# Row sums of the last norm on VectorE, and repeated products behind the last four gathers

## The edit

VectorE makes the squares of the last rows and their sums as one `scalar_tensor_tensor`, where ScalarE made them with `Square`. Behind the products of gathers 28, 29 and 30 TensorE makes five products of the identity with 256 columns of constants, into a bank that nothing reads afterwards, and behind those of gather 31 four.

```diff
-            sp.wait_ge(S("z"), 3)
+            sp.wait_ge(S("z"), 2)
...
             load_sqrt()
-            act.wait_ge(S("z"), 2)
-            act.activation(z_sq, z_rows, ACT.Square, accum_out=z_ssq).then_inc(S("norm_sq"), 1)
             act.wait_ge(S("norm_ssq"), 5)
...
-            dve.tensor_tensor(z_rows, z_rows, x_rows, ALU.add).then_inc(S("z"), 1)
+            own.after(dve.tensor_tensor(z_rows, z_rows, x_rows, ALU.add))
+            dve.scalar_tensor_tensor(z_sq, z_rows, 1.0, z_rows, ALU.mult, ALU.mult, accum_out=z_ssq).then_inc(S("norm_sq"), 1)
             dve.wait_ge(S("norm_std"), 5)
...
                 m.then_inc(S("uv_used"), 1)
+                if i >= GATHERS - 4:
+                    keep_busy(1, 5 if i < GATHERS - 1 else 4)
```

## The program it belongs to

```python
def peer_ffn(u, w_q, sub_keys, expert_u, expert_v):
    ...
        ue = jnp.take(expert_u, expert, axis=0)
        ve = jnp.take(expert_v, expert, axis=0)
        h = jax.nn.gelu(jnp.einsum('thkd,td->thk', ue, xc).astype(F32), approximate=False)
        return jnp.einsum('thk,thkd->td', (gate * h).astype(xc.dtype), ve)
...
    x = x + gt_ffn[:, None, :] * peer_ffn(u, peer_w_q[l], peer_sub_keys[l], peer_u[l], peer_v[l])
    return rmsnorm_2(x, final_g)
```

## Where the time went without the edit

| what | value |
| --- | --- |
| time, median of 3 runs (lowest to highest) | 671.87 us (669.84 to 672.23) |
| the profiled execution's own time | 674.66 us |
| its span on the slowest core (core 4) | 672.9 us |
| spans of the eight cores | 656.6 to 672.9 us |
| TensorE / VectorE / ScalarE / GpSimd busy, of the span | 84% / 64% / 46% / 15% |
| TensorE clock granted, mean on core 4 | 0.889 |
| the 32 gathers' products (L2391), busy | 34.4 us |
| idle time of TensorE ahead of them | 72.0 us |

### Profiler output for the unedited kernel

How to read it: one execution, slowest core, us unless ns; L and a number is a source line. 1 busy time by engine, 2 the same in 40 slices (tenths; PEclk the granted TensorE clock), 3 DMA queues, 4 the chain that set the end, 5 groups by cost and what they waited for, 6 DMA issues and landing times.

```text
span 672.9 us, 14159 instructions; the slowest of 8 cores (656.6 to 672.9 us)
## 1 busy us (share of the span) xinstructions
PE 563.6 (84%) x5810; PEld 499.9 (74%) x5810; DVE 432.8 (64%) x801; ACT 311.1 (46%) x614; POOL 99.9 (15%) x143
## 2 busy tenths in 40 slices
PE   6899998999989999999999999999889873233333
PEld 5899998899977999999999995998788642000001
DVE  3554898886646778886888768565643316954444
ACT  5654653676535655665555653566524312200001
POOL 0026900000000000000000001000692004233320
PEclk9999998999998999999999999989989777555555
DMA  8875388765592677786779841555563514999994
GB/s 237 297 250 132 121 242 259 245 226 174 187 330 91 215 236 244 242 249 227 250 252 293 301 126 62 208 195 202 179 194 136 190 64 147 320 338 344 343 347 168
DMA packets 35777, 149.07 MB, mean 222 GB/s; under 512 B 4096, under 2 KB 4608, under 8 KB 30464
## 3 DMA queue, kind: packets, MB, share of 16 engines
q1 hardware_dynamic: 30528, 112.89, 51.6%
q0 software_dynamic: 4608, 33.56, 14.5%
q10 hardware_dynamic: 576, 1.71, 0.7%
HBM read 148.01 MB, written 0.13 MB: 220 GB/s over the span
## 4 chain that ended last, share of the span: by engine, by line
PE 59%; DMA 17%; DVE 14%; issue 6%; ACT 3%; SPq 0%; POOL 0%; DVEq 0%; ACTq 0%; POOLq 0%
PE bank L1740 14%; PE bank L1741 13%; PE bank L1742 13%; DMA arena<-in_uv,arena 10%; DMA raw<-in_w_in 5%; PE bank L2226 4%; DVE w_lo L1048 2%; DMA raw<-in_w_up 2%; ACT w_hi L649 2%; PE bank L2051 2%; DVE arena L1162 1%; PE bank L1790 1%; PE bank L2391 1%; PE bank L2348 1%; PE bank L1780 1%
## 5 line engine op out<-in xcount | busy, mean ns | idle before, releaser
L1740 PE MATMUL bank<-x_pair,w_hi 128*128 128x256 f32 x800 | 234.1, 293 | 7.8 <-DVE x_pair L1090 2.0
L1741 PE MATMUL bank<-x_pair,w_hi 128*128 128x256 f32 x800 | 228.7, 286 | 0.0
L1742 PE MATMUL bank<-x_pair,w_lo 128*128 128x256 f32 x800 | 228.5, 286 | 0.0
L1048 DVE TENSOR_TENSOR w_lo<-raw,w_hi 128x1024 fp32r<-128x1024 f32 x122 | 150.3, 1233 | 54.3 <-ACT w_hi L649 53.6
L1740 PEld LDWEIGHTS bank<-x_pair,w_hi 128*128 128x128 f32 x800 | 156.0, 195 | 16.5 <-issue 6.6
L1741 PEld LDWEIGHTS bank<-x_pair,w_hi 128*128 128x128 f32 x800 | 156.0, 195 | 0.1
L1742 PEld LDWEIGHTS bank<-x_pair,w_lo 128*128 128x128 f32 x800 | 155.8, 195 | 0.0
L649 ACT ACTIVATE w_hi<-raw 128x1024 fp32r<-128x1024 f32 x122 | 128.5, 1053 | 21.9 <-DMA raw<-in_w_in 14.8
L2391 PE MATMUL bank<-arena 128*32 128x256 f32 x256 | 34.4, 634 | 72.0 <-DVE arena L1607 72.0
L2391 PEld LDWEIGHTS bank<-arena 128*32 128x32 f32 x256 | 6.7, 142 | 99.1 <-DVE arena L1607 98.9
L1599 DVE SCALAR_TENSOR_TENSOR arena<-arena 128x1024 f32<-128x1024 f32 x32 | 39.2, 1226 | 41.3 <-DMA arena<-in_uv,arena 41.2
(11 more groups left out here) (349 smaller groups left out, 819.5 us busy)
## 6 DMA issues: line engine op xcount, KB each, us to landing
raw<-in_w_in SPq DMA_DIRECT2D x54, 512.0 KB, 5.5
arena<-in_ada SPq DMA_DIRECT2D x48, 512.0 KB, 6.7
raw<-in_w_up SPq DMA_DIRECT2D x44, 512.0 KB, 6.1
raw<-in_w_down SPq DMA_DIRECT2D x22, 512.0 KB, 5.7
spare<-in_w_q SPq DMA_DIRECT2D x5, 1024.0 KB, 6.2
raw<-in_w_branch SPq DMA_DIRECT2D x8, 512.0 KB, 6.3
raw<-in_w_out SPq DMA_DIRECT2D x8, 512.0 KB, 5.2
spare<-in_w_out SPq DMA_DIRECT2D x8, 512.0 KB, 4.5
```

The lines of the kernel that those rows point to most:

```text
L1048: dve.tensor_tensor(w_lo[:, s], raw[:, s], w_hi[:, s].bitcast(F32), ALU.subtract).then_inc(lo_ready, 1)
L1740: pe.matmul(o, w, xh, start=start, stop=False, skip_group_check=True)
L1741: pe.matmul(o, w, xl, start=False, stop=False, skip_group_check=True)
L1742: return pe.matmul(o, wl, xh, start=False, stop=stop_, skip_group_check=True)
```

## On the chip

Slower: a run takes 0.77% more time than it did.

The changed kernel takes 678.08 us (median of 5 runs) against 671.96 us; the ratio to the kernel before is 1.0077, 95% interval 1.0050 to 1.0104. It is slower by 3.4 to 7.0 us, 5.2 in the middle. One of the five runs (695.08 us) was in a slow state, its cores 0 to 3 at a granted clock of 0.84 to 0.85 against 0.90 to 0.91 on the others; the ratios in this document compare fast runs alone, which is why 1.0077 is less than 678.08 over 671.96.

What follows compares the result with a forecast made beforehand. The gathers' arrivals were taken to bound the kernel's end. The last product 3.1 to 4.75 us later, less small gains, gave a loss of 2.7 to 4.4, taken as 3.6 us: 675.4 us, 8 times in 10 between 672.8 and 678.6.

Steps and rivals of the forecast that it cites:

- The main cause: TensorE's order, last gathers: repeated products stand ahead of wanted ones; five are 4.3 us at half clock against 1.4 us idle.
- The clock: TensorE, gapless from 660.6 on: the clock's rise was expected at 664.0 to 667.4; the whole sum hangs on it.
- The early bound: Clock rise at 664.0, with TensorE gapless from 660.6: the last product ends at 670.6, 3.1 us later than before.
- The price of a set: TensorE, one gather's product and five repeated ones: each product about 0.85 us at half clock, 0.43 at full.
- an early rise: Clock up at 664.0: last product ends 3.1 us later; the low end of the sum is 2.7 us.
- What the change gives back: Behind the last product: moving the squares to VectorE gains perhaps 0.05 us, the norm's product 0.3 at full clock.
- to fit beside VectorE's work: TensorE behind gather 31: the four repeated products, 1.7 us, just fit beside VectorE's work.
- The middle of the forecast: Whole kernel: a loss of 3.6 us out of 2.7 to 4.4, as the slowest of eight cores leans late.
- a late rise: Clock up only at 667.4: the last product ends 4.75 us later than before; the high end of the sum is 4.4 us.

## Afterwards

### Why the prediction was right, and which of its terms were off

The prediction was a loss of 2.7 to 4.4 us, 3.6 us for the slowest core, and a time of 675.4 us in a range of 672.8 to 678.6. The time is 678.08 us, near the upper end of the range, and the loss 5.2 us (interval 3.4 to 7.0).

**The main cause, as forecast:** five repeated products stand in TensorE's program order ahead of a gather's product that is wanted at once. After the change, VectorE waits 5.54 us instead of 1.77 for the last product, and the multiplication by the gate comes 4.1 us later behind gather 31's dot product (mean of eight cores). With the repeated products taken out and VectorE's part kept, that stretch is 3.57 to 3.58 us again, as before the change, and the ratio 1.0006 (0.9981 to 1.0031); with the repeated products alone it is 7.73 us and the ratio 1.0063 (1.0042 to 1.0084). "The MATMULs themselves stay in program order", says the Trainium skill (TensorE: Matmul & The Clock Gate, "Part 2: What happens when you issue a matmul"). The trace agrees: gather 29's weights were ready at 662.60 and its product started at 664.58, behind the five.

**How the 4 us add up.** On the slowest core gather 29's product starts 1.93 us later than its weights allow, and gather 30's 2.36 us later, because a set (a gather's product and five repeated ones, 2.93 us at full clock) is longer than the gathers' spacing (2.49 us). Gather 31's product would have followed 0.85 us behind that of gather 30; it follows 2.93 us behind, and is 4.44 us late. It ends 0.44 us sooner by the full clock: 4.00 us.

**The clock, within the forecast but for the slowest core.** It rises from 0.50 to 1.00 while TensorE is gapless, on the slowest core 3.2 us after the last idle time; the forecast let it come between 3.4 and 6.8. On the eight cores it rose after 3.2 to 6.0 us. That is worked out from the mean granted clock of the 10 us from the start of gather 28's product on, 0.84 on the slowest core down to 0.70, as on core 7:

```profile
654.36:664.36 10.00, 10.00 (x47) 6.25 (x48) 3.20 (x7) 1.89 (x4) 0.00 (x0) 0.70 0.32 127
```

The early bound equals the 3.4 us from 548 to a rise near 551.4 in the kernel before (mean clock 0.64 between 550 and 552). But 548 is only where the row that was read begins: the timeline of that core shows TensorE gapless from 547.26 on, 4.2 us ahead of that rise:

```profile
547.26 3.64 PE L2348 MATMUL bank<-spare,arena 128*32 128x256 f32 x32 [0.98 <-DVE arena L1511]
```

With the repeated products alone, a core whose clock rose 5.5 us after the last idle time lost 5.15 us in the stretch behind gather 31's dot product (8.72 less 3.57). The Trainium skill puts it so: "the default state is throttled, and activity releases the throttle" (TensorE: Matmul & The Clock Gate, "Part 1: The HAM clock gate"). The change agrees, 0.50 before and 1.00 after; with repeated products of 64 columns instead of 256 it does not, since there too TensorE's records were gapless for 13.3 us on one core and the clock stayed at 0.50.

**The price of a set was too small.** The forecast took 0.85 us at half clock for a repeated product and as much for a gather's, 5.1 us a set, and half of that at full clock, 2.55. With the repeated products alone, a set at half clock took 5.58 us on one core, 1.01 from the gather's product to the first repeated one and 4.57 for the five. At full clock after the change it takes 2.93 us, 0.56 and 2.36. Of the 0.38 us that are missing, 0.24 are half of the error at half clock and 0.14 came with the halving. From the second of the last four products to the last, two sets, the forecast had 5.1 us and the slowest core took 5.85. These 0.75 us are most of why an early rise, forecast to cost 3.1 us up to the last product, cost 4.0.

**What the change gives back was too large.** The forecast was 0.05 us for VectorE's part and 0.3 for the norm's product. Measured, the stretch from the gate's multiplication to the store shrank by 0.16 us, from 3.11 to 2.95, and with the repeated products alone by as much. So it comes from the full clock, and VectorE's part, worth 0.07 us by itself, adds nothing beside the repeated products. The norm's product did shrink from 0.59 to 0.28 us, but it starts 0.28 us after the row sums are ready, where it started about 0.05 after them before: the four behind gather 31, forecast to fit beside VectorE's work, do not quite. With these four alone left, and none ahead of the gathers' products, that stretch grew to 4.30 us (mean), the ratio to 1.0028 (1.0009 to 1.0047).

**Where the number was lucky.** The middle of the forecast, 3.6 us, leaned to a late rise on the slowest core. In the traced run that core had the earliest rise of the eight. By the forecast's own prices an early rise costs 2.7 us; the dearer sets and the smaller gain brought it to 3.8 (4.00 less 0.16). So the sum came out near 3.6 by errors that went opposite ways.

**What stays open.** The traced loss is 3.9 us in the mean of the cores, the measured one 5.2. The interval holds both, and with the repeated products alone the two are closer (4.0 traced, 4.2 by the ratio); which core is the slowest changes from run to run, and nothing here tells the rest from that.

### What to carry to other kernels

Work made only to raise TensorE's clock stands in program order ahead of what is wanted next, so it must fit the idle time at half clock; here 1.4 us was idle, and the first five took 3.4 us even on the core whose clock rose soonest. Look also for places where two products come back to back, as the last two did: whatever stands between them is paid in full. Weigh the price against what the faster clock can shorten afterwards, here three products of 0.44 us each and one of 0.3.

### What had not been expected of the hardware

With the repeated products cut from 256 to 64 columns, TensorE's records on core 7 are gapless from 657.84 to 671.16 us, and its clock stays at 0.50; the other cores' did not rise either. With 256 columns it had risen 3.2 to 6.0 us after the last idle time on all eight cores. So here a TensorE that the profile shows as busy throughout did not raise the clock. The shorter products were also no bargain: five took 2.33 us at half clock, and in their record of 2.40 us the weight loads show 2.21 us:

```profile
662.19 2.21 PEld L1746 LDWEIGHTS bank<-kept 128*128 128x128 f32 x10 [0.81 <-issue]
```

That the weight loads set this price is not shown. Their records also grow with the columns: with 256 columns at half clock (core 2, the repeated products alone) the ten show 3.92 us beside a record of 4.64 for the products, so a long weight load may be one that waits. No run here took them away.
